# The first loads of an encoder layer in order of use

**Profile.** The page is one execution under the profiler, slowest core; times in us unless marked ns, Lnnn a source line. Parts: engine busy times, 40 slices in busy tenths (PEclk is TensorE's granted clock), DMA queues, the critical chain, the costliest instruction groups (busy, mean ns, idle before and its releaser), DMA issues.

```text
span 1313.0 us, 26802 instructions; the slowest of 8 cores (1294.5 to 1313.0 us)
## 1 busy us (share of the span) xinstructions
PE 1096.4 (84%) x9376; PEld 809.4 (62%) x9376; DVE 637.8 (49%) x1241; ACT 573.4 (44%) x1147; POOL 426.3 (32%) x434
## 2 busy tenths in 40 slices
PE   0269988898988688887568877899999999999996
PEld 0147767787665455554355554677686867768683
DVE  3337778988463345446567757332232323222231
ACT  2277666667555465565456556212121312212120
POOL 1515766876533201100134534013131212213102
PEclk9979989999999899899879989899999999999998
DMA  9964885452499777625577874501010100101000
GB/s 288 230 240 146 221 229 194 148 174 66 114 144 151 109 152 129 137 66 178 159 269 253 271 244 157 209 1 65 1 65 1 65 33 33 65 1 65 1 33 32
DMA packets 47410, 168.78 MB, mean 129 GB/s; under 512 B 5296, under 2 KB 13232, under 8 KB 44336
## 3 DMA queue, kind: packets, MB, share of 16 engines
q1 hardware_dynamic: 40656, 126.81, 28.6%
q0 software_dynamic: 4752, 24.53, 13.3%
q10 hardware_dynamic: 1872, 15.73, 3.8%
HBM read 162.06 MB, written 46.82 MB: 159 GB/s over the span
## 4 chain that ended last, share of the span: by engine, by line
PE 59%; DMA 12%; issue 8%; DVE 8%; ACT 7%; POOL 3%; SPq 1%; ACTq 0%; DVEq 0%; POOLq 0%
PE psum L932 23%; PE psum L954 12%; PE psum L628 5%; DMA x<-xp 4%; DMA x_s<-xb 3%; PE psum L716 2%; PE psum L882 2%; PE psum L608 2%; PE psum L703 2%; DVE cv L1389 2%; PE psum L611 2%; DMA m_t<-m 2%; DMA qT_s<-qT_own 2%; POOL xs L1798 2%; ACT cv L1057 1%
## 5 line engine op out<-in xcount | busy, mean ns | idle before, releaser
L932 PE MATMUL psum<-hfT,Wfi 128*128 128x256 bf16 x2816 | 313.0, 273 | 3.6 <-DVE hfT L1702 3.1
L932 PEld LDWEIGHTS psum<-hfT,Wfi 128*128 128x128 bf16 x2816 | 275.7, 98 | 38.4 <-issue 4.6
L1738 DVE TENSOR_TENSOR gu<-psum,sg 128x256 bf16<-128x256 f32 x176 | 73.9, 424 | 210.3 <-ACT sg L1301 208.9
L1301 ACT ACTIVATE sg<-psum 128x256 f32<-128x256 f32 x176 | 66.5, 383 | 238.6 <-PE psum L932 235.9
L1798 POOL TENSOR_SCALAR xs<-x,st 128x1024 f16<-128x1024 f32 x55 | 159.1, 2892 | 9.7 <-POOL st L1792 9.7
L954 PE MATMUL psum<-Wfo,gu 128*128 128x512 bf16 x704 | 153.3, 379 | 0.0
L628 PE MATMUL psum<-hT,Wk 128*128 128x258 bf16 x1024 | 127.5, 279 | 9.5 <-DVE cv L1392 7.1
L954 PEld LDWEIGHTS psum<-Wfo,gu 128*128 128x128 bf16 x704 | 68.9, 98 | 81.4
L628 PEld LDWEIGHTS psum<-hT,Wk 128*128 128x128 bf16 x1024 | 99.5, 100 | 25.0 <-issue 10.3
L1949 POOL TENSOR_TENSOR xb<-tt,xb 128x1024 f32<-128x1024 f32 x12 | 28.2, 2349 | 226.7 <-DVE tt L1761 226.7
L594 PE MATMUL psum<-ident_h,xs 128*128 128x128 f16 x512 | 42.6, 232 | 70.7 <-POOL xs L1798 50.7
(11 more groups left out here) (245 smaller groups left out, 1817.3 us busy)
## 6 DMA issues: line engine op xcount, KB each, us to landing
x<-xp SPq DMA_DIRECT2D x67, 512.0 KB, 4.9
wm<-w_mod SPq DMA_DIRECT2D x32, 512.0 KB, 4.6
wfi_s<-w_fi POOLq DMA_DIRECT2D x16, 704.0 KB, 16.1
Wfi<-wfi_s ACTq DMA_DIRECT2D x7, 1408.0 KB, 9.0
xb<-xp SPq DMA_DIRECT2D x16, 512.0 KB, 5.5
out<-oo SPq DMA_DIRECT2D x16, 512.0 KB, 2.9
x_s<-xb SPq DMA_DIRECT2D x13, 512.0 KB, 6.1
Wfo<-wfo_s SPq DMA_DIRECT2D x2, 2816.0 KB, 17.8
```

What stands on the lines that cost most here:

```text
L932: ins = pe.matmul(banks[m % 4][:, half * 256:(half + 1) * 256], lhsT=Wfi[kc][:, c0:c0 + 128], rhs=hfT_ring[gi % 2][:, kc, :], start=(kc == ...
L1738: dve.tensor_tensor(out=gu[f], in0=banks[m % 4][:, 256:512], in1=sg_ring[m % 3], op=ALU.mult).then_inc(s_gu, 1)
```

**Timings so far.**

- time, median of 3 runs: 1311.38 us (1309.54 to 1317.26)
- time of the profiled execution: 1314.55 us
- its span on the slowest core (core 7): 1313.0 us
- spans of the 8 cores: 1294.5 to 1313.0 us
- granted TensorE clock, share of full speed: 0.956 to 0.962
- TensorE matmuls busy: 1096.4 us, 84% of the span
- VectorE, ScalarE, GpSimd busy: 637.8, 573.4, 426.3 us
- TensorE busy in the first 100 us: 27.7 us
- DMA traffic: 168.78 MB, mean 129 GB/s

**Task.**

```python
def rms_norm(x, g):
    xf = x.astype(jnp.float32)
    out = xf * lax.rsqrt(jnp.mean(xf * xf, axis=-1, keepdims=True) + EPS)
    return (out * g.astype(jnp.float32)).astype(x.dtype)
...
    mod = jax.nn.silu(c) @ w_mod + b_mod
    shift1, scale1, gate1, shift2, scale2, gate2 = [m[:, None, :] for m in jnp.split(mod, N_MOD, axis=-1)]

    hmix = rms_norm(x, g_norm1) * (1.0 + scale1) + shift1
    proj = hmix @ w_in
    q_a, k_a, v_a, q_m, k_m, v_m, o_m, gates = jnp.split(proj, IN_SPLITS, axis=-1)

    att = banded_attention(q_a.reshape(b, s, N_HEADS_ATT, HEAD_DIM_ATT), ...)
    att = rms_norm(att, g_attn_out).astype(x.dtype)

    qk = jax.nn.silu(centred_dwconv(jnp.concatenate([q_m, k_m], axis=-1), conv_w, conv_b))
...
    h_fwd = mlstm_chunkwise(qm, km, vm, i_f, f_f)
    h_bwd = flip(mlstm_chunkwise(flip(qm), flip(km), flip(vm), flip(i_b), flip(f_b)))
...
    mix = jnp.concatenate([att, h_m], axis=-1) @ w_out
    x = x + gate1 * mix

    hff = rms_norm(x, g_norm2) * (1.0 + scale2) + shift2
    gte, up = jnp.split(hff @ w_ffn_in, 2, axis=-1)
    ff = (jax.nn.silu(gte) * up) @ w_ffn_out
    return x + gate2 * ff            # then a last rms_norm
```

**Modification.**

- The loads are issued in another order: constants in two parts, modulation matrices between the x tiles, then Wv, the last two matrices, Wk, x tiles 5 to 11.
- Wv and Wk are loaded as float32 by a hardware queue; ScalarE casts Wv in one instruction, VectorE casts Wk in four. Before, GpSimd's software queue cast them in the load.
- `w_mod1` is laid out so that matrix p holds the rows of shift columns p and of scale columns p. VectorE makes the modulation columns in four groups, each ahead of the first supertile's evacuation that uses it.
- `c` is loaded as one row, silu is taken of that row, TensorE spreads it over 128 partitions with a row of ones, and ScalarE copies it from PSUM.
- The 32 edge rows become tile 4, with 32 partitions; the halo tiles become tiles 33 and 34 and are transposed at supertile 7. Their masks move to the 24 edge columns and to the evacuation of the halo keys and values.
- Key blocks 0 to 2 come before supertile 1's transposes. The norms have steps of their own in the order ("n1": square and rstd, "n2": scaling). Tiles 1, 3, 4, 5, 7, 9, 16, 33 are scaled by ScalarE, 6, 8, 10, 11 by VectorE, the rest by GpSimd. Before, ScalarE scaled 4 to 15.
- The exponential of the sinks is taken with the first gates. The products of modulation columns 16 to 47 start a supertile later.

The diff, cut to its core:

```diff
@@ -19,7 +19,7 @@
 NFC = DFF // 128
 NG = 67
 WV = 552
...
+EDGE, HALO = 4, (33, 34)
+ON_ACT, ON_DVE = (1, 3, 4, 5, 7, 9, 16, 33), (6, 8, 10, 11)
+
+
+def normed(S, i):
+
+    special = {1: [[9, 10], [11, 12], [13, 14], [15]], 2: [[16], [17, 18], [19], [20]], 3: [[21, 22], [23], [24], [25]],
+               5: [[30], [31], [32, 33], [34]], 6: [[35], [36], [37], [38]], 7: [[39, 40], [41], [42], [43]]}
+    if S in special:
+        return special[S][i]
+    return [g for g in [10 + 4 * S + i if S < 5 else 12 + 4 * S + i] if g < NG]
+
+
+def with_norms(order):
+    L = []
+    for key in order:
+        L.append(key)
+        if key[0] == "v" and key[1]:
+            L += [("n1", g) for g in normed(*key[1:])]
+        if key[0] == "k" and key[1]:
+            L += [("n2", g) for g in normed(*key[1:]) if g in ON_ACT + ON_DVE]
+    return L
+
+
 def order_a():
-    L = [("xt", 0, i) for i in range(4)]
-    for i in range(4):
-        L += [("v", 0, i), ("xt", 1, i)]
-    L += [("hx", i) for i in range(4)] + [("k", 0, i) for i in range(4)]
+    L = [("xt", 0, i) for i in range(4)] + [("hx", 0)] + [("v", 0, 0), ("v", 0, 1), ("v", 0, 2), ("n1", 5), ("v", 0, 3), ("n1", 6)]
+    L += [("k", 0, 0), ("n2", 5), ("n2", 6), ("n1", 7), ("k", 0, 1), ("n1", 8), ("n2", 7), ("n2", 8), ("k", 0, 2),
+          ("xt", 1, 0), ("xt", 1, 1), ("k", 0, 3), ("xt", 1, 2), ("xt", 1, 3)]
     for S in range(1, 12):
         for i in range(4):
-            L += [("xt", S + 1, i), ("v", S, i)] + lagged(S, i) + [("k", S, i)]
+            ts = [i] if S > 3 else [(), (), (0, 1), (2, 3)][i] if S < 3 else [(), (0, 1), (2,), (3,)][i]
+            xts = [("xt", S + 1, t) for t in ts]
+            if S > 3:
+                L += xts + [("v", S, i)] + lagged(S, i) + [("k", S, i)]
+            else:
+                L += [("v", S, i)] + lagged(S, i) + xts + [("k", S, i)]
+            if S == 7 and i == 0:
+                L += [("hx", 1), ("hx", 2)]
         if S == 10:
             L.append(("kvh",))
     att = attention()
...
-        return ("xt", 4 * (o // 4) + 4) if o < 8 else ("hx", 4) if o < 11 else ("xt", 4 * ((o - 3) // 4) + 4)
+        if o == EDGE:
+            return ("hx", 2)
+        if o in HALO:
+            return ("hx", 4)
+        return ("xt", 4 * ((o if o < EDGE else o - 1 if o < HALO[0] else o - 3) // 4) + 4)
 
     def tile_no(S, t):
-        return 4 * S + t if S < 2 else 3 + 4 * S + t
+        return t if S == 0 else 1 + 4 * S + t if S < 8 else 3 + 4 * S + t
+
+    def rows_of(g):
+        return slice(0, 32 if g == EDGE else 128)
 
     with contextlib.ExitStack() as stack:
...
@@ -569,14 +611,20 @@
 
             def hx(key):
                 i = key[1]
-                b = open_(ev, key).bitcast(F16)[:, 0:768].rearrange("p (a b) -> p a b", a=2)
                 if i == 0:
-                    pe.wait_ge(s_xs, 11)
-                for a in range(2):
-                    for t in range(3):
-                        kc = 2 * i + a
-                        ins = pe.transpose(out=b[:, a, t * 128:(t + 1) * 128], in_=xs_ring[t][:, kc * 128:(kc + 1) * 128],
-                                           identity=ident_h)
+                    b = open_(ev, key).bitcast(F16)[:, 0:256].rearrange("p (a b) -> p a b", a=8)
+                    pe.wait_ge(s_xs, EDGE + 1)
+                    for kc in range(8):
+                        ins = pe.transpose(out=b[:, kc, :], in_=xs_ring[EDGE][0:32, kc * 128:(kc + 1) * 128],
+                                           identity=ident_h[0:32, 0:32])
+                else:
+                    b = open_(ev, key).bitcast(F16).rearrange("p (a b) -> p a b", a=4)
+                    pe.wait_ge(s_xs, HALO[1] + 1)
+                    for a in range(4):
+                        for t in range(2):
+                            kc = 4 * (i - 1) + a
...
@@ -619,8 +667,8 @@
                 W = Wk if kind == "k" else Wq
                 if j == 0 and kind == "k":
                     pe.wait_ge(s_edge, 2 * S + 2)
-                    if S == 0:
-                        pe.wait_ge(s_w["k"], 16)
+                if S == 0:
+                    pe.wait_ge(s_w["k"], j + 1)
                 if j == 0 and kind == "q" and S == 12:
                     pe.wait_ge(s_w["own"], 64)
                 for half in range(2):
...
@@ -895,6 +947,11 @@
             step = {"hx": hx, "xt": xt, "v": v, "k": conv, "q": conv, "kt": kt, "kv": kv, "gt": gt, "gc": gc, "kvh": kvh,
                     "kava": kava, "qa": qa, "o": o, "go": go, "sp": sp_, "sc": sc, "po": po, "aT": aT, "kvf": kvf,
                     "g1": g1, "endA": endA, "bq": bq, "E": E, "S": S_, "Rf": R, "Rb": R, "kvb": kvb, "hT": hT, "op": op}
+            pe.wait_ge(s_ini, 1)
+            pe.wait_ge(s_silc, 1)
+            for half in range(2):
+                ins = pe.matmul(pairs[0][:, half, :], lhsT=one1, rhs=scrow[0:1, half * 512:half * 512 + 512], start=True, stop=True)
+            ins.then_inc(s_mm["hx"], 1)
             for key in ev.order:
                 if key[0] in step:
                     step[key[0]](key)
...
@@ -958,25 +1015,37 @@
 
         @block.scalar
         def _(act):
-            for p in range(4):
+            act.wait_ge(s_ini, 2)
+            act.activation(out=st_ring[7][:, 3:4], in_=mhalf[:, 0:1], func=AF.Silu)
+            for p in (1, 3):
                 act.dma_start(out=wp_ring[p], in_=w_mod1[p]).then_inc(s_wp[p], 16)
             act.wait_ge(s_crow, 16)
-            act.activation(out=scrow, in_=scrow, func=AF.Silu).then_inc(s_silc, 1)
+            act.activation(out=scrow[0:1, :], in_=scrow[0:1, :], func=AF.Silu).then_inc(s_silc, 1)
+            act.wait_ge(s_mm["hx"], 1)
+            act.copy(out=scrow.rearrange("p (a b) -> p a b", a=2), in_=pairs[0]).then_inc(s_silc, 1)
 
             def scale(g):
+                r = rows_of(g)
                 act.wait_ge(s_rs, 2 * g + 2)
-                if g == 4:
-                    act.wait_ge(s_xs, 4)
-                act.activation(out=xs_ring[g % 8], in_=x_ring[x_slot[g]], func=AF.Identity,
-                               scale=st_ring[g % 8][:, 2:3]).then_inc(s_xs, 1)
+                act.wait_ge(s_xs, g)
+                act.activation(out=xs_ring[g % 8][r], in_=x_ring[x_slot[g]][r], func=AF.Identity,
+                               scale=st_ring[g % 8][r, 2:3]).then_inc(s_xs, 1)
 
             def square(g):
                 act.wait_ge(s_x[x_slot[g]], 16 * x_nth[g])
                 if g >= 8:
                     kind, n = xs_user(g)
                     act.wait_ge(s_mm[kind], n)
-                act.activation(out=xs_ring[g % 8], in_=x_ring[x_slot[g]], func=AF.Square,
-                               accum_out=st_ring[g % 8][:, 0:1]).then_inc(s_sq, 1)
+                r = rows_of(g)
+                act.activation(out=xs_ring[g % 8][r], in_=x_ring[x_slot[g]][r], func=AF.Square,
+                               accum_out=st_ring[g % 8][r, 0:1]).then_inc(s_sq, 1)
+
+            def n1(key):
+                square(key[1])
+
+            def n2(key):
+                if key[1] in ON_ACT:
+                    scale(key[1])
 
             def v(key):
                 S, i = key[1:]
@@ -1010,14 +1079,11 @@
                     gates(S // 2 - 1)
                 if i == 2 and S == 12:
                     weights(5)
-                if S == 0:
-                    square(8 + i)
-                    scale(8 + i)
-                elif 12 + 4 * S + i < NG:
-                    square(12 + 4 * S + i)
 
             def gates(h):
                 act.wait_ge(s_gb, h + 1)
+                if h == 0:
+                    act.activation(out=esink, in_=esink, func=AF.Exp).then_inc(s_silc, 1)
                 act.activation(out=ge_t, in_=gb_t[:, :, 4:8], func=AF.Exp, scale=-1.0).then_inc(s_ge, 1)
                 act.wait_ge(s_ge, h + 1)
                 if h >= 1:
...
@@ -1168,16 +1234,17 @@
                     load_wfi(2)
                     load_wfi(3)
 
-            for g in range(8):
-                square(g)
-                if g >= 5:
-                    scale(g - 1)
-            scale(7)
-            act.wait_ge(s_const, 16 * 4)
-            act.activation(out=esink, in_=esink, func=AF.Exp).then_inc(s_silc, 1)
-            def hx(key):
-                square(12 + key[1])
-                scale(12 + key[1])
+            square(0)
+            square(1)
+            scale(1)
+            square(2)
+            square(3)
+            scale(3)
+            square(EDGE)
+            scale(EDGE)
+            act.wait_ge(s_crow, 32)
+            act.copy(out=Wv, in_=wv_f).then_inc(s_w["v"], 1)
+            act.wait_ge(s_const, 32)
 
             def k_of(n):
                 return NT - 1 - n
...
-            def mod_done(first):
-                lo, hi, sc_, g = (0, 16, 8, g1_c) if first else (16, 48, 32, g2_c)
-                dve.wait_ge(s_gemv, hi)
-                n = 0 if first else 2
```

(221 more changed lines are left out.)

61 lines of the change are left out of this document (32 added, 29 removed).

**Forecast.** The prediction took the start to be bound by bytes, with x tiles arriving and being scaled late. From 1311.4 us it took 29 for supertile 1's earlier start and added 2 for moved work: 1284 us, range 1272 to 1298.

**Outcome.** The kernel now needs 1.4% more time.

| | before | after |
|---|---|---|
| time, median of 4 runs | 1311.45 us (1309.54 to 1317.26) | 1329.48 us (1327.18 to 1332.89) |
| ratio, 95% interval | | 1.0136 [1.0113, 1.0158] |
| profiled execution | 1314.55 us | 1329.22 us |
| its span, slowest core | 1313.0 us | 1327.7 us |
| mean span of the 8 cores | 1304.5 us | 1321.8 us |

A forecast was written before the change was run, and what follows sets the result against it.

The forecast's parts named there:

- The start is bound by bytes, at about 300 GB/s: First 35 us: DMA engines busy 0.87 to 1.01 of the time at 254 to 340 GB/s, TensorE doing nothing.
- The 13.1 MB before the first value land at 46 us, and the first value comes at 50: Kernel start: loads at about 300 GB/s, then product, modulation and latency; first value matmul at 50 us, before at 56.14.
- By 72 us tiles 5 to 8 are scaled, and supertile 1 starts at 74: 29 us gained: After four values (61 us) and four key blocks (72 us), supertile 1 starts at about 74 instead of 103.4 us.
- The copies of Wv and Wk hide behind loads: At the start, the copies of Wv and Wk, about 4.5 us each, mostly hide behind loads.
- Afterwards the order is nearly the old one: After supertile 1's start the order stays nearly as before; the 29 us less are all on the chain.
- The halo rows: At the start, 32 edge rows replace three full tiles, and key block 0 no longer waits for supertile 1.
- The waits of 16.50 and 19.91 us for x tiles beside the loads of the own rows' weights stay: Beside the own-weight loads, x waits of 16.50 and 19.91 us stay, since their triggers move along.
- 2 us for work moved onto ScalarE and VectorE: Scalings and products moved to ScalarE and VectorE take 2 us off the gain.
- The strongest way to the other side: DMA limits until 200 us, x waits absorb most of the start's gain: about 1302 us; within 1% had chance 0.11.

**Why the prediction was wrong.**

The prediction was 1284 us (1272 to 1298), 27 us faster, with a chance of 0.02 for slower by over 1%. Measured were 1329.48 us, 18 us slower.

**The main cause.** The start was shortened by putting norms off. The kernel before had squared and scaled the tiles of supertile 2 when supertile 1 began; the changed one first touched tile 9, the first of supertile 2, after supertile 1's first value block ("norm" is a tile's square, rstd and scaling). With only those norm steps moved back ahead of supertile 1, those of supertiles 1 and 2 one to a step, and the loads of x that follow them, the ratio to the kernel before fell from 1.0136 [1.0113, 1.0158] to 1.0038 [1.0014, 1.0062], 13 of the 18 us. In the trace the loss is TensorE's: between the starts of supertiles 1 and 4 it idled some 15 us more, and its matmuls took 6.5 us longer at a granted clock of 0.889 in place of 1.000. A second cause, by the trace, is the halo tiles in the middle of the row of tiles: 14.0 us were lost between supertiles 6 and 8 (3.3 came back by 9), and 7.4 when these tiles had buffers of their own and the norms kept their step. That run has only two times, 1326.5 and 1331.5 us, ratios 1.009 and 1.013, so its gain is shown in the trace and not in the time.

Point by point:

- *The start is bound by bytes, at about 300 GB/s.* Right until 35 us, with the DMA busy 0.85 and 0.99 of the time from 0 to 20 and from 20 to 35 us. From 35 to 50 us it was 0.67, as the loads of the last two matrices waited for products.
- *The 13.1 MB before the first value land at 46 us, and the first value comes at 50.* It came at 58.4 us (mean of the cores), later than the 55.9 before. The groups of products stand between evacuations, so VectorE waited 17.4 us for the first transposes and then made 12 of 16 products one after the other, from 40.1 to 57.3 us on the slowest core, with the evacuations between them: a chain of VectorE that the prediction didn't have. With all products made first the value came at 55.3. There the bytes kept to the forecast, the last matrix had landed at 46.7 us on the core looked at, but products, evacuations and transposes took 7.5 us more, where 4 had been allowed.
- *By 72 us tiles 5 to 8 are scaled, and supertile 1 starts at 74: 29 us gained.* 14.4 us were gained. The tiles had room to be squared earlier, but their steps stand behind the value blocks in the order: the first square ran at 67.1 us, the last scaling at 76.5, the values at 87.3. The prediction took the landing of bytes for the moment of the work.
- *The copies of Wv and Wk hide behind loads.* Right: ScalarE's took 3.85 us and ended at 44.9, VectorE's ended at 63.9, before the first key block at 68.1.
- *Afterwards the order is nearly the old one.* This is the step that turned the result round. The diff shows it: when supertile 1 begins, the kernel before has normed all of supertile 2 and the first tile of 3, the changed one only its own last tile; five tiles of lead are gone. The forecast counted the whole stretch up to 103.4 us before as delay of supertile 1, but part of it was squares, rstd and scalings that ran until 97 us. They were work that supertile 2 lived on. Of the gain, 21.7 us were lost again by supertile 4, of these 11.9 for want of the norms.
- *The halo rows.* "32 edge rows in place of three full tiles" was booked as removed. Two of the three tiles only moved, to where eight buffers have no room for them, and where their evacuation stands between those of supertile 8.
- *The waits of 16.50 and 19.91 us for x tiles beside the loads of the own rows' weights stay.* In part: on the slowest core one was left, of 13.95 us, and on the chain of work that ended last the waits for x between 100 and 200 us fell from 26.3 to 9.4 us (mean of the cores). Supertile 4 took 23.6 us instead of 26.9. This was no loss.
- *2 us for work moved onto ScalarE and VectorE.* Their busy totals moved by less than 5 us in 1313; no run shows the term by itself.
- *The strongest way to the other side: DMA becomes the limit until 200 us, the waits for x grow, time 1302.* That the start's gain would be given back was right; the mechanism was not this one. The waits for x shrank, as just said. With norms and transposes in an order like the old one 8 to 10 us were still lost between supertiles 1 and 4, with the DMA busy 0.93 to 1.00 from 120 to 180 us on the core looked at; yet with norm lead, halo buffers and products undone the waits for x were 3.4 us of that stretch's chain, and 12.0 before. What these 8 to 10 us hang on stays open.

Undoing the three things at once (norm lead, halo buffers, products) gave 0.9995 [0.9968, 1.0022]. With the transposes of supertiles 3 and 4 put back ahead of the values as well it was 0.9962 [0.9933, 0.9992], an interval that overlaps the other. So without these faults the change is worth 0.7% at most, by the lower end of the second interval: with the three undone supertile 1 starts 16.1 us sooner, and 9.6 us of it go between supertiles 1 and 4, 6.6 between 6 and 8.

Not told apart: the share of buffers and of norm steps in the halo's loss, and that of norms and of the loads that follow them in the main one. Not tried: tiles 12 to 15 scaled by ScalarE (1.15 us a tile) as before, in place of GpSimd (2.85 us). Putting the transposes of supertiles 3 and 4 back ahead of the values, which looked like the rest of the loss, changed supertile 4's start by less than 2 us.
